# Final waits for the output stores: on SyncE behind the closing barrier, in place of GpSimd in front of it

## What was changed

The waits for `final_vals` are taken out of GpSimd's part of the block. They are issued on SyncE after the block has been closed, so they stand behind its barrier. The values waited for are the same.

```diff
             @block.gpsimd
             def _(h):
                 replay(PL, h)
-                for smh, v in final_vals:
-                    if v:
-                        h.wait_ge(smh, v)
 
             @block.tensor
             def _(h):
...
             @block.vector
             def _(h):
                 replay(DVE, h)
+        for smh, v in final_vals:
+            if v:
+                nc.sync.wait_ge(smh, v)
     return nc
```

## The program it belongs to

```python
def reference(x, c, ...):
    c_act = silu(c)
    sh1, sc1, gt1, sh2, sc2, gt2, sh3, sc3, gt3 = split(c_act @ w_mod + b_mod)
    h = ada_rmsnorm(x, g_ffn1, sh1, sc1)
    x = x + 0.5 * gt1 * swiglu_ffn(h, w_ffn1_in, w_ffn1_out)
    proj = ada_rmsnorm(x, g_mix, sh2, sc2) @ w_in
    u_val, u_gate, u_x, u_y = split(proj)
    y_conv = conformer_conv_group(u_val, u_gate, ...)
    y_rnn = rglru_group(u_x, u_y, ...)
    x = x + gt2 * (concatenate([y_conv, y_rnn]) @ w_out)
    h = ada_rmsnorm(x, g_ffn2, sh3, sc3)
    x = x + 0.5 * gt3 * swiglu_ffn(h, w_ffn2_in, w_ffn2_out)
    f_shift, f_scale = split(c_act @ w_fmod + b_fmod)
    return ada_rmsnorm(x, g_final, f_shift, f_scale)
```

## The kernel as it stood

| what | before |
|---|---|
| median of 3 runs | 2371.24 us (2370.72 to 2375.65) |
| the profiled execution: time | 2372.01 us |
| its span, from the first to the last instruction | 2370.5 us (cores: 2345.0 to 2370.5) |
| PE busy | 2254.4 us (95%) |
| DVE busy | 1325.7 us (56%) |
| ACT busy | 955.7 us (40%) |
| POOL busy | 283.3 us (12%) |
| mean granted TensorE clock, slowest core | 0.987 of full speed |

### One profiled run, no edit

How to read it: one execution, slowest core, us unless ns; L and a number is a source line. 1 busy time by engine, 2 the same in 40 slices (tenths; PEclk the granted TensorE clock), 3 DMA queues, 4 the chain that set the end, 5 groups by cost and what they waited for, 6 DMA issues and landing times.

```text
span 2370.5 us, 34236 instructions; the slowest of 8 cores (2345.0 to 2370.5 us)
## 1 busy us (share of the span) xinstructions
PE 2254.4 (95%) x10933; PEld 1013.2 (43%) x10933; DVE 1325.7 (56%) x2143; ACT 955.7 (40%) x1486; POOL 283.3 (12%) x544
## 2 busy tenths in 40 slices
PE   1999999999999899999999999999999999999996
PEld 0444444444444344444444444444444444444444
DVE  6333334524434475774786386486487587477523
ACT  3213213203111434644655436426446556454522
POOL 0012110020000111201200120111111111110000
PEclk9999999999999999999999999999999999999998
DMA  9899799799877675644655565556456456464453
GB/s 263 186 240 208 201 199 226 206 226 259 207 186 182 177 204 172 208 152 156 203 193 182 177 195 191 160 165 227 143 175 217 160 171 213 149 187 147 138 187 101
DMA packets 124240, 446.86 MB, mean 189 GB/s; under 512 B 18864, under 2 KB 21296, under 8 KB 123056
## 3 DMA queue, kind: packets, MB, share of 16 engines
q1 hardware_dynamic: 93040, 332.54, 43.8%
q0 software_dynamic: 31024, 112.13, 21.5%
HBM read 426.87 MB, written 71.30 MB: 210 GB/s over the span
## 4 chain that ended last, share of the span: by engine, by line
PE 85%; DMA 8%; ACT 2%; issue 2%; DVE 2%; POOL 1%; SPq 0%; ACTq 0%; DVEq 0%; POOLq 0%
PE ps L465 82%; DMA sb_fs<-b 4%; PE ps L1214 2%; DMA sb_x<-x 2%; DMA sb_fs<-w 1%; DMA sb_hidA<-wmod 1%; POOL sb_x L425 1%; DMA y<-sb_x 1%; PE ps L876 1%; ACT sb_sgf L442 0%; ACT L442 0%; DVE sb_rstdm L449 0%; ACT sb_x L442 0%; DVE sb_ntmp L445 0%; DMA sb_cs<-bm 0%
## 5 line engine op out<-in xcount | busy, mean ns | idle before, releaser
L465 PE MATMUL ps<-sb_hb,sb_fs 128*128 128x512 bf16 x5632 | 1250.3, 383 | 47.0 <-DMA sb_fs<-b 17.5
L465 PEld LDWEIGHTS ps<-sb_hb,sb_fs 128*128 128x128 bf16 x5632 | 554.6, 99 | 727.2 <-issue 80.9
L465 PE MATMUL ps<-sb_hidA,sb_fs 128*128 128x512 bf16 x2222 | 491.3, 379 | 1.0 <-DVE sb_hidA L449 1.0
L442 ACT ACTIVATE sb_sgf<-ps 128x512 f32<-128x512 f32 x352 | 205.7, 592 | 436.7 <-PE ps L465 414.9
L449 DVE TENSOR_TENSOR sb_hidA<-ps,sb_sgf 128x512 bf16<-128x512 f32 x286 | 195.4, 688 | 268.6 <-PE ps L465 197.6
L465 PEld LDWEIGHTS ps<-sb_hidA,sb_fs 128*128 128x128 bf16 x2222 | 217.1, 98 | 262.5 <-issue 1.9
L465 PE MATMUL ps<-sb_hb,sb_cs 128*128 128x512 bf16 x992 | 224.1, 379 | 0.7 <-DMA sb_cs<-bm 0.5
L1204 POOL DMA_DIRECT2D sb_urep<-sb_ub x256 | 131.3, 521 | 688.6 <-PE ps L465 317.9
L445 DVE SCALAR_TENSOR_TENSOR sb_x<-ps,sb_gth,sb_x 128x512 f32<-128x512 f32 (+1 forms) x131 | 96.6, 738 | 177.8 <-PE ps L465 171.9
L442 ACT ACTIVATE sb_ntmp<-sb_x 128x512 f32<-128x512 f32 (+1 forms) x170 | 104.4, 623 | 216.0 <-DVE sb_x L445 109.1
L445 DVE SCALAR_TENSOR_TENSOR sb_ux<-sb_ub,sb_vecs,sb_ux 128x512 f32<-128x512 bf16 x240 | 179.6, 749 | 9.8 <-DVE sb_ux L445 0.5
(11 more groups left out here) (119 smaller groups left out, 1368.8 us busy)
## 6 DMA issues: line engine op xcount, KB each, us to landing
sb_fs<-b SPq DMA_DIRECT2D x396, 512.0 KB, 4.3
sb_cs<-bm SPq DMA_DIRECT2D x78, 512.0 KB, 3.9
sb_x<-x POOLq DMA_DIRECT2D x96, 256.0 KB, 8.1
sb_cs<-wmod SPq DMA_DIRECT2D x46, 512.0 KB, 15.5
sb_rs<-bm SPq DMA_DIRECT2D x34, 512.0 KB, 4.7
sb_fs<-w POOLq DMA_DIRECT2D x33, 512.0 KB, 10.6
b<-sb_fs SPq DMA_DIRECT2D x33, 512.0 KB, 9.7
b<-w POOLq DMA_DIRECT2D x33, 512.0 KB, 10.4
```

Source lines behind the costliest of these rows:

```text
L442: return Op(ACT, lambda h: [h.activation(out=out, in_=in_, func=func, **kw)], reads, writes, cost, tset)
L465: out.append(h.matmul(ps[:, bank, :], lhsT=l, rhs=r, start=(first and k == 0), stop=(last and k == n - 1)))
```

## A guess before measuring

TensorE was taken to bound most of the span, with the change acting on each core's closing sequence. Moving GpSimd's drain cuts 8.7 us, so the 2371.2 us median becomes 2362.6 us, range 2360.5 to 2366.0 us.

## Measured

Change in run time: -0.46%.

| what | before | after |
|---|---|---|
| median of all runs, this comparison | 2436.23 us (8 runs, 2370.72 to 2583.89) | 2367.11 us (8 runs, 2362.55 to 2679.84) |
| median of the undisturbed runs | 2373.45 us (4 runs, to 2377.26) | 2364.17 us (5 runs, to 2368.21) |
| ratio after to before | | 0.9954, interval 0.9937 to 0.9971 |
| profiled execution: time, and span of the slowest core | | 2366.02 us, 2365.0 us |
| spans of its cores | | 2337.8 to 2365.0 us |

Three of the eight runs after took 2444 us or more, with a lower clock on the cores of one die, and four of the eight before took 2495 us or more; the others are called undisturbed, and their medians and the ratio are the ones to read. The kernel is faster by 0.46%, which is 10.9 us of 2373, with an interval from 6.9 to 14.9 us.

What follows compares the result with a forecast made beforehand.

Steps and rivals of the forecast that it cites:

- The cause: Closing sequence of each core: GpSimd's closing drain of 8.562 us would move about 100 us before the end, beside the matmuls.
- The predicted gain: End of the span: 8.7 us less, the drain and the barrier behind it, about 2361.8 us in place of 2370.5.
- The sum at the end: SyncE reaches the barrier at 2359.8 us, the waits by 2360.0; waits end at 2361.7, span at about 2361.8 us.
- the base of the sum: Whole kernel time: the median before, 2371.2 us, from which the forecast of 2362.6 us was reached.
- the room left above it: Whole kernel time: upper end of the range, 2366.0 us, over the forecast of 2362.6 us.
- The way to the other side: Before the end: early drain unfinished under stores or holding VectorE, 8.6 us return, could read 2376.5 us; chance of slower 0.02.

## Afterwards

### Why the prediction was right about the cause and too narrow about the time

**The cause is GpSimd's closing drain, and it was read rightly.** The prediction said that the 8.56 us drain that GpSimd began after its final waits set the end, and that without the waits it would run some 100 us earlier, beside the matmuls. The trace after shows that: the drain starts at 2262.2 us, right behind GpSimd's last store, takes 9.13 us there, and is done 92 us before the barrier. The tail, from the start of the last store's issue to the end of the span, fell from 11.0 to 11.2 us to 2.2 to 2.3 us on all eight cores. The predicted gain was 8.7 us, and the tail lost 8.8.

**The runs show that it is the drain, and neither the engine that waits nor the barrier.** With the waits moved to SyncE but left in front of the barrier, the tail was 2.4 to 2.6 us and the ratio 0.9973 (0.9950 to 0.9995). With the waits left on GpSimd but behind the barrier, the tail was 2.2 to 2.3 us and the ratio 0.9956 (0.9937 to 0.9976). With the waits not moved at all, and only one more drain put ahead of them, the tail was 2.5 to 2.8 us. In each of them the long drain ran early; where it still stood behind the waits, with a second one after it, the tail was 11.1 to 11.3 us and the ratio 1.0 (0.9979 to 1.0022). Of the 8.8 us, the place behind the barrier accounts for about 0.2: its 0.2 us now pass while the last store is still landing, for which the waits then stand 1.3 us.

**The sum at the end held.** It had SyncE through the barrier 0.8 us after the start of the last store's issue (2360.0 less 2359.25) and the end 2.5 us after it, as the last store lands. Measured: the barrier's events 0.7 us and the end 2.3 us after it (2363.4 and 2365.0, with the issue at 2362.7).

**The step that failed is the base of the sum and the room left above it.** The prediction subtracted the 8.7 us from 2371.24 us, the median of three runs of the kernel before, and set the upper end of its range 3.4 us above its 2362.6. The measured median of all eight runs is 2367.11 us, which is 4.5 us above the forecast and 1.1 us above the upper end of 2366.0. These 4.5 us have two parts. The first is 1.6 us, by which the median of the five undisturbed runs, 2364.17 us, lies above the forecast. The base was too low: the median of the undisturbed runs before is 2373.45 us in the comparison, 2.2 us above the base, which the larger difference between these medians (9.3 us for 8.7) gives back in part; 20 undisturbed runs of the kernel before, taken later, have 2372.7 us, and this less 8.7 is 2364.0. The second part is 2.9 us: three of the eight runs took 2444 us or more, so that the median of all eight is the mean of the two slowest of the other five, 2366.02 and 2368.21. The prediction put both at nothing. Even its own three runs reached 2375.65 us, which less 8.7 is 2367.0, above its range.

**Why the base is loose.** The time is that of the slowest of eight cores, whose long part varies by itself: the last store's issue began at 2335.5 to 2362.7 us on the eight cores of one execution, with the same program on each. The undisturbed runs after reach from 2362.55 to 2368.21 us, and the 20 of the kernel before from 2367.24 to 2384.04 us. What lengthens this part in one core or another was not looked into.

**The difference was sized rightly.** 8.7 us is a ratio of 0.9963, inside the measured 0.9937 to 0.9971. It is 0.6 us short of the difference between the two medians of undisturbed runs (9.3 us) and 2.2 us short of the measured ratio's middle value (10.9 us). No row of the tail shows this excess, and it is within what the runs scatter. The mean span of all eight cores is steadier than the slowest one: it was 2360.4 us in the 20 undisturbed runs before and 2352.1 us in the five after, 8.3 us less.

**The way to the other side did not come.** The prediction's rival had the early drain not finish while stores are under way, or hold VectorE beside the last matmuls, so that 8.6 us come back before the end. The drain finished in 9.13 us. In the 9.2 us of the drain VectorE did its four operations in 2.25 us, against 2.22 us in the same stretch without it, TensorE was busy 9.15 us, and from GpSimd's last store to SyncE's last store it took 100.5 to 100.6 us on every core, as before.

**What the drain waits for.** The Trainium skill, page "PSUM — Partial Sum Buffer", section "Engine vs sequencer instructions", says that a drain "waits for the engine to go fully idle". On VectorE the trace of the kernel before agrees: its closing drain starts at 2355.7 us with operations still running, takes 2.907 us and so ends at 2358.6 us, as does its last operation.

```profile
L1455 DVEq DRAIN  x1: 2907/2907/2907, 2355.7 to 2355.7; - x1
```

```profile
2355.30 3.26 DVE L445 SCALAR_TENSOR_TENSOR sb_x<-sb_x,sb_gsf,sb_rstdo 128x256 f32<-128x256 f32 x8 [1.48 <-ACT sb_rstdo L442]
```

By that sentence alone, GpSimd's drain behind the waits should have been short, as it had issued nothing for 100 us, and all its stores had landed. The trace shows 8.562 us there on each core, so the sentence does not price a drain on GpSimd. A drain behind another one with no issue between them took 40 to 47 ns, one with a single DMA issue since the last drain 131 ns, and one with 390 issues since 8.555 us. What GpSimd does in that time was not shown. That it is left over from its own DMA issues fits these four numbers, though the runs do not separate the number of issues from their kind or from the time since the last drain. The transfers themselves are ruled out: the DMA share was 0.00 while the drain ran.

### What to carry to other kernels

Look at the drains of each engine at the end of a program, with their starts, before taking the end for given. If one engine has a long drain and finished its own work early, let it drain early: put the last waits on an engine whose drain is short, or behind the barrier, or put a drain in front of the waits; each of the three ways took 8.5 to 8.8 us from the tail here, in the mean of the cores. For a gain of 0.4%, compare a stretch that every core shows, as the tail does here, and not two medians of the slowest core: over 20 undisturbed runs of the kernel before, the times scattered over 17 us.

### What the hardware showed beyond expectation

- GpSimd's drain takes 8562 ns behind a list of 540 DMA issues, with everything landed and GpSimd silent for 100 us. Right behind the last issue, with transfers under way, it takes 9.133 us in the slowest core after and 9.13 to 9.83 us on all eight. The lowest of these is about the 8.56 us and the 0.54 us of the last issue, at whose start the drain's start is recorded too; that the drain first waits for this issue and then takes its 8.56 us is an inference.
- A second drain with no issue between takes 40 to 47 ns, a drain with one issue behind the last one 131 ns, and with 390 issues 8555 ns. I had expected first a fixed price for each drain, and then a fixed price for any issue, and both were wrong.
- The other engines' drains in the same closing block are shorter: in the kernel before 0.13 us on SyncE, 0.30 on TensorE, 0.54 on ScalarE and 2.9 on VectorE, which still had work to finish. SyncE had issued DMA transfers all through the kernel too, but the profile lists them under another queue: q1, "hardware_dynamic", against q0, "software_dynamic", for those of GpSimd. Whether this is why GpSimd's drain is long was not shown.
